# GpSimd makes the first two of the three sums of squares of the pre-norms, between its weight transfers

**Profile.** One profiled execution on the slowest core, in us unless ns is written; L12 is line 12 of the kernel. 1 busy time (PEld: TensorE's weight loads), 2 busy tenths in 40 slices (PEclk: granted clock), 3 DMA queues, 4 the chain that ended last, 5 costly groups with the idle time before them and its releaser, 6 DMA issues.

```text
span 2450.2 us, 44972 instructions; the slowest of 8 cores (2438.8 to 2450.2 us)
## 1 busy us (share of the span) xinstructions
PE 2367.1 (97%) x16660; PEld 1433.2 (58%) x16660; DVE 1106.7 (45%) x2073; ACT 998.8 (41%) x1817; POOL 246.7 (10%) x470
## 2 busy tenths in 40 slices
PE   5899999999999999999999999999998999999998
PEld 4555556665667655556665555665565666555566
DVE  2256551345661446572145664053657206465612
ACT  2444442244452445453244453244535324444422
POOL 1100111111011000011010000100000101001000
PEclk9999999999999999999999999999999999999999
DMA  9686888988568865377656465776544655645462
GB/s 185 102 130 101 124 134 148 157 140 144 107 107 137 184 130 95 59 129 118 101 94 110 72 129 103 121 172 117 100 73 84 115 101 91 109 70 97 75 119 61
DMA packets 77249, 278.43 MB, mean 114 GB/s; under 512 B 8752, under 2 KB 11952, under 8 KB 76976
## 3 DMA queue, kind: packets, MB, share of 16 engines
q0 software_dynamic: 67104, 244.35, 60.8%
q1 hardware_dynamic: 9936, 31.21, 3.9%
HBM read 509.60 MB, written 14.17 MB: 214 GB/s over the span
## 4 chain that ended last, share of the span: by engine, by line
PE 84%; DVE 7%; DMA 5%; issue 3%; ACT 2%; DVEq 0%; POOL 0%; ACTq 0%; POOLq 0%
PE pall L608 84%; DMA wslot<-w_in 3%; DVE big L1127 2%; DMA wslot<-w_ff 2%; DVE hu L1127 2%; DVE att L1127 1%; DVE hu L1161 1%; DVE xT L1127 0%; ACT L977 0%; ACT big L1041 0%; ACT L1039 0%; ACT rstd L977 0%; ACT big L968 0%; DVEq L96 0%; ACT rstd L979 0%
## 5 line engine op out<-in xcount | busy, mean ns | idle before, releaser
L608 PE MATMUL pall<-hu,wslot 128*128 128x384 bf16 (+2 forms) x7776 | 1287.9, 323 | 31.8 <-DMA wslot<-w_in 12.6
L608 PEld LDWEIGHTS pall<-hu,wslot 128*128 128x128 bf16 x7776 | 752.0, 98 | 523.0 <-issue 74.5
L608 PE MATMUL pall<-big,wslot 128*128 128x384 bf16 (+3 forms) x5640 | 895.1, 314 | 3.0 <-DVE big L1127 2.4
L608 PEld LDWEIGHTS pall<-big,wslot 128*128 128x128 bf16 x5640 | 534.0, 98 | 322.0 <-issue 9.1
L1127 DVE TENSOR_TENSOR big<-big 128x384 bf16<-128x384 bf16 (+3 forms) x571 | 247.8, 445 | 411.5 <-ACT big L1041 302.1
L1041 ACT ACTIVATE big<-pall 128x384 bf16<-128x384 f32 (+1 forms) x384 | 177.2, 481 | 244.8 <-PE pall L608 242.7
L1127 DVE TENSOR_TENSOR att<-att,Etab 128x1024 bf16<-128x1024 f32 (+1 forms) x144 | 171.5, 1193 | 121.5 <-ACT att L1055 121.5
L1055 ACT ACTIVATE att<-pall 128x1024 f32<-128x1024 f32 x140 | 143.1, 1022 | 137.6 <-DVE att L1127 72.5
L1127 DVE TENSOR_TENSOR big<-pall,big 128x384 bf16<-128x384 f32 (+1 forms) x288 | 154.0, 542 | 99.3 <-PE pall L608 71.6
L1127 DVE TENSOR_TENSOR hu<-hu,rstd 128x768 f32<-128x768 f32 (+2 forms) x100 | 89.8, 898 | 234.0 <-ACT rstd L979 232.8
L1455 POOL DMA_DIRECT2D wslot<-w_ff x192 | 101.4, 529 | 842.2 <-PE pall L608 841.8
(11 more groups left out here) (97 smaller groups left out, 1026.5 us busy)
## 6 DMA issues: line engine op xcount, KB each, us to landing
wslot<-w_ff POOLq DMA_DIRECT2D x192, 512.0 KB, 10.6
wslot<-w_in POOLq DMA_DIRECT2D x150, 512.0 KB, 10.5
wslot<-w_ada POOLq DMA_DIRECT2D x48, 512.0 KB, 12.3
wslot<-w_brc POOLq DMA_DIRECT2D x24, 512.0 KB, 7.5
wslot<-w_bra POOLq DMA_DIRECT2D x24, 512.0 KB, 6.2
wslot<-w_o POOLq DMA_DIRECT2D x24, 512.0 KB, 6.6
xT<-xin SPq DMA_DIRECT2D x12, 768.0 KB, 11.3
yout<-xT SPq DMA_DIRECT2D x20, 384.0 KB, 12.6
```

What stands on the lines that cost most here:

```text
L608: return pe.e.matmul(out, lhsT=lhsT, rhs=rhs, start=start, stop=stop, **kw)
```

**Timings so far.**

- time, median of 3 (us): 2450.25
- profiled execution: its own time / its span on the slowest core (us): 2451.71 / 2450.2
- the eight cores' spans (us), granted TensorE clock: 2438.8 to 2450.2, 0.994 to 0.996
- TensorE matmul busy: 2367.1 us (97%)
- VectorE busy: 1106.7 us (45%), 2073 instructions
- ScalarE busy: 998.8 us (41%)
- GpSimd busy: 246.7 us (10%), 470 instructions
- DMA queue of the weights, share of the 16 engines: 60.8%
- chain that ended last: PE 84%, DVE 7%, DMA 5%, issue 3%, ACT 2%

**Task.**

```python
def rms_norm(x, g):
    y = x * lax.rsqrt(jnp.mean(x * x, axis=-1, keepdims=True) + RMS_EPS)
    return y * g

h = rms_norm(x, g_pre1) * (1 + sc1) + sh1
proj = h @ w_in                       # conv, q, k, v and gates
...                                   # short convolution, windowed attention, merge
mixed = (g_conv * y_conv + g_attn * y_attn) @ w_o
x = x + ga1 * rms_norm(mixed, g_post1)
h2 = rms_norm(x, g_pre2) * (1 + sc2) + sh2
ff = square(relu(h2 @ w_ff1)) @ w_ff2
x = x + ga2 * rms_norm(ff, g_post2)
```

**Modification.** The first two sums of each pre-norm are made by GpSimd (`e.tensor_tensor`, f32, in place, 48 instructions in all); the third stays on VectorE and waits for GpSimd's second. The sums of "post1" stay on VectorE. GpSimd now walks PLAN too: it makes a sum where the list has it, and issues the next slice's transfer behind the step that uses up the slice in the slot (`used_up`), instead of running through the transfers alone.

```diff
+def used_up(s):
+    if s[0] == "mod":
+        return [("mod", s[1], s[2], i) for i in range(4)]
...
+    if s[0] not in ("dense", "four", "ff2", "v") or TL[s[1]].side == 0:
+        return []
+    head = ("pass", TL[s[1]].group, s[2])
...
+    if s[0] == "ff2":
+        return [head + (W_FF2 + 2 * s[3] + s[4],)]
...
+    p_sum = signal("p_sum")
...
         def summed(which, t, l, i):
             lo = lo_of(which, t, l)
+            by_pool = which != "post1"
+            if by_pool and i < 2:
+                return
             acc = squares(which, t, 0)
             out = square_sums(which, t) if i == 2 else acc
             dve.wait_ge(a_sq, which, t, l, 2 * i + 3)
-            if i:
+            if by_pool:
+                dve.wait_ge(p_sum, which, t, l, 1)
+            elif i:
                 dve.wait_ge(v_norm, "sum", which, t, l, i - 1)
...
     def gpsimd_program(pool):
         e = pool.e
-        for k, key in enumerate(WORDER):
+        issued = {"n": 0}
+        freed = set()
+
+        def next_slice():
+            k = issued["n"]
+            issued["n"] += 1
             if k >= NWSLOT:
                 pool.wait_ge(ps_full, "w", k - NWSLOT)
-            w_here[k % NWSLOT].done(e.dma_start(out=wslot[:, k % NWSLOT, :], in_=wsource(key)), (k,))
+            w_here[k % NWSLOT].done(e.dma_start(out=wslot[:, k % NWSLOT, :], in_=wsource(WORDER[k])), (k,))
...
+        def summed(which, t, l, i):
+            lo = lo_of(which, t, l)
+            acc = squares(which, t, 0)[:, :, lo:T]
+            pool.wait_ge(a_sq, which, t, l, 2 * i + 3)
+            if i:
+                pool.wait_ge(p_sum, which, t, l, i - 1)
+            p_sum.done(e.tensor_tensor(out=acc, in0=acc, in1=squares(which, t, i + 1)[:, :, lo:T], op=ALU.add), (which, t, l, i))
+
+        for _ in range(NWSLOT):
+            next_slice()
+        for s in PLAN:
+            if s[0] == "sum" and s[1] != "post1" and s[4] < 2:
+                summed(*s[1:])
+            freed.update(used_up(s))
+            while issued["n"] < len(WORDER) and WORDER[issued["n"] - NWSLOT] in freed:
+                next_slice()
```

More of the change, by code:

```diff
@@ L388, in weight_order @@
     return out
+def used_up(s):
+    if s[0] == "mod":
+        return [("mod", s[1], s[2], i) for i in range(4)]
+    if s[0] == "h_kv":
+        return [("pass", 0, 0, W_KV)]
+    if s[0] == "kvout":
+        return [("pass", NTILE // 2 - 1, s[1], W_KV)] if s[2] == 2 else []
+    if s[0] == "fin":
+        return [("pass", NTILE // 2 - 1, DEPTH - 1, W_FF2 + 2 * s[1] + s[2])] if s[3] else []
+    if s[0] not in ("dense", "four", "ff2", "v") or TL[s[1]].side == 0:
+        return []
+    head = ("pass", TL[s[1]].group, s[2])
+    if s[0] == "v":
+        return [] if TL[s[1]].has_s or s[1:] == (1, 0) else [head + (W_KV,)]
+    if s[0] == "ff2":
+        return [head + (W_FF2 + 2 * s[3] + s[4],)]
+    tiles = [s[3:]] if s[0] == "dense" else s[3] if s[4] == 1 else []
+    return [head + (slice_of(kind, m)[0],) for kind, m in tiles if kind not in ("k", "v") and slice_of(kind, m)[1] == 1]
 WORDER = weight_order()
@@ L1451, in gpsimd_program @@
         e = pool.e
-        for k, key in enumerate(WORDER):
+        issued = {"n": 0}
[3 more added lines that the diff above has]
+            issued["n"] += 1
             if k >= NWSLOT:
                 pool.wait_ge(ps_full, "w", k - NWSLOT)
-            w_here[k % NWSLOT].done(e.dma_start(out=wslot[:, k % NWSLOT, :], in_=wsource(key)), (k,))
+            w_here[k % NWSLOT].done(e.dma_start(out=wslot[:, k % NWSLOT, :], in_=wsource(WORDER[k])), (k,))
             for l in range(DEPTH):
-                if key == (("pass", 0, 0, W_FF1), ("pass", 2, 0, W_FF1 - 1))[l]:
+                if WORDER[k] == (("pass", 0, 0, W_FF1), ("pass", 2, 0, W_FF1 - 1))[l]:
                     if l > 0:
```

**Estimate beforehand.** The prediction took TensorE to bound the kernel, busy for 2367.1 of 2450.2 us. Its terms, -12 + 5 + 10, came to about +3 us; it forecast 2454 us, range 2438 to 2480.

**After the run.** Change in run time: +1.7%.

With the change the kernel takes 2493.76 us, the median of six executions (lowest 2488.0), against 2449.91 us of before (lowest 2449.46): ratio 1.0173, 95% interval 1.016 to 1.0186. The profiled execution took 2488.0 us; its slowest core, core 3, spans 2486.5 us where the same core spanned 2444.8 us before.

The account below looks back on a forecast made before the run.

Parts of the forecast that it names:

- VectorE's neighbouring steps cost 10 us: VectorE steps near GpSimd's sums: they may be stretched, for which the forecast allowed 10 us more.
- GpSimd's sums take up to 12 us off the path: Pre-norms where TensorE waits: with about ten norms holding it up, moving two sums to GpSimd gains at most some 12 us.
- The sum, -12 + 5 + 10 us: Whole kernel: gain on the path, later weight transfers and stretched VectorE steps together give about +3 us.
- the whole change moves inside about one per cent: TensorE's waits on VectorE's writes to the squares' tile: 25.2 us in 17 places, taken to bound the change's whole effect.
- the rival: Residual steps: VectorE stands still while GpSimd adds, up to 45 us over 48 sums, 2472 us with half on path; even odds.
- The price of an addition: One sum on GpSimd: likely 1.9 us, twice VectorE's 0.95 us, as no row showed GpSimd doing arithmetic.
- 1.9 us fit between two squares 2.8 us apart: Spread norms: squares come about 2.8 us apart, so a GpSimd sum of 1.9 us fits between them.
- up to 2 us come back where the three sums stand together: Norms with adjacent sums (3.07 us, TensorE waiting 2.14 us): GpSimd makes the first two earlier, regaining up to 2 us.
- the transfers behind the sums cost 5 us: GpSimd's list: weight transfers queue behind the sums, adding 5 us to TensorE's 12.6 us of waits on w_in.
- The size of the gain, some 12 us at most: Path in front of TensorE: about ten norms that hold it up give back at most some 12 us.

**Why the prediction was wrong.**

The main cause is the length of GpSimd's additions, which the chain in front of TensorE pays in one of two ways. An addition of 128 x 768 f32 takes GpSimd 1.80 us undisturbed and 1.98 us in the mean, VectorE 0.96 us. While GpSimd reads its operands from SBUF, the on-chip memory in which x, its squares and the residual lie, a VectorE step with two operands there stands still (0.96 us became 2.38 us). 32 of the 48 additions ran beside such steps, those that make the residual in front of a norm; TensorE's waits for the sums of these norms grew by 17.9 us on the profiled core. The other 16 ran beside no such step, two by two and mostly for 3.76 us, in front of the third sum; there TensorE's waits grew by 17.3 us. This core's time grew by 41.7 us in all, 12.3 us of it by a lower clock of TensorE.

Runs show both. With 48 additions on GpSimd that nobody waited for, and all sums still on VectorE, the kernel took 1.8% longer, as much as with the change (1.7%); VectorE's own sums stood still there too, so the equal size is in part chance. With memsets in place of these additions, which read nothing, it took what it took before (ratio 0.9995). With the change and the sums held back until the residual was done, it took 2502.65 and 2503.05 us, though the residual steps grew by only 6.8 us instead of 32.5: the additions' own length costs as much. With the change and additions of a twelfth of the length it was 0.3% faster than before.

- **That VectorE's neighbouring steps cost 10 us** is the first step that failed. The two residual steps (the scaling of a chunk and its addition to x) grew by 32.5 us over the kernel (80.5 to 103.5 and 80.0 to 89.5 us), and TensorE's waits behind them by 17.9 us.
- **That GpSimd's sums take up to 12 us off the path** is the second. All of TensorE's waits for VectorE's writes to the squares' tile rose by 34.5 us on the same core, where the forecast had them fall; 17.3 us of that came at norms where nothing stood still. The forecast gave an addition's own length, 1.9 us, no cost on the path.
- **The sum, -12 + 5 + 10 us**, measured on the core whose time grew by 41.7 us: +17.3 where -12 stood, -2.8 for the transfers, +17.9 for the neighbours, +12.3 for TensorE's clock, which had no term, and -3.0 in other waits. (The forecast's own sum, +3 us, gives 2453 us rather than 2454.)
- **That the whole change moves inside about one per cent, since all of TensorE's waits of this kind are 25.2 us**, failed: waits that exist bound what can be won, not what new waits can cost. The change stayed within 2%, as forecast, but at 1.7% and for another reason than this band. The range, up to 2480 us, did not cover the rival at its full price either, 2450 + 45 us, though that had even odds.
- **The price of an addition**, taken as 1.9 us, held: 1.98 us in the mean.
- **That 1.9 us fit between two squares 2.8 us apart** failed. That gap is not free time on the memory: VectorE makes the next residual step in it. With the addition in the gap, squares begin 3.9 us apart instead of 2.5 and 3.3 us (a pre2 norm of side 1, the second of the two tiles that a core works on at a time).
- **The rival, that VectorE stands still while GpSimd adds, with half of the 48 additions on the path and 2472 us**, was a right mechanism, at even odds. Its price was about right too: 0.95 us for each addition, against 32.5 us for 32 additions, 1.0 us each. It had no price for the own length of the other 16 additions, nor for the clock. That the loss, 44 us by the medians and 42 us by the ratio, comes near 48 times its price (45 us) is chance.
- **That up to 2 us come back where the three sums stand together** (pre2 norms of side 0, the first of the two tiles) did not happen. The last square that they need was there 4.6 us before the first of them began, but in GpSimd's list they stood behind a transfer that waited for TensorE, and then ran one behind the other for 3.76 us; TensorE waited 3.13 us where it had waited 2.14 us, and in three other norms of this kind, where it had waited for no sum, as long.
- **This lateness is no separate cure.** With the sums put right behind their squares those waits vanished, and TensorE waited 3.18 us for the step behind the stretched residual instead; the kernel took 1.8% longer than before. With the sums held back until the residual was done, VectorE's steps there had their 0.96 us again and TensorE waited for the additions themselves; the kernel took 2502.65 and 2503.05 us. Beside the residual the additions delay it, behind it they delay the norm.
- **That the transfers behind the sums cost 5 us** did not show: TensorE's wait for w_in went from 9.5 to 6.7 us on the profiled core, and over the eight cores from 4.3 to 12.6 us before to 5.4 to 9.2 us; with the new order of the transfers and all sums on VectorE the ratio was 1.0005.
- **The size of the gain, some 12 us at most**, was right for additions that take next to no time: 8 us with additions of a twelfth of the length.
- **The rest is TensorE's clock**, for which the forecast had no term. Of the 41.7 us by which core 3 grew, 29.4 us are waits and 12.3 us slower matmuls; the granted clock went from 0.995 to 0.989 of full speed. The windows below are two stretches behind one wait of 3.13 us (it ended at 1472.44) and one behind a wait of 3.15 us (it ended at 1070.08); columns are the stretch, its length, PE busy, granted clock, DMA share and GB/s.

```profile
1472.00:1476.00 4.00, 3.56 (x12) 0.50 1.04 194
1476.00:1480.00 4.00, 4.00 (x19) 0.69 0.62 112
1070.00:1074.00 4.00, 3.92 (x25) 1.00 1.06 163
```

After the one wait TensorE ran at half its clock, 1.2 GHz, for more than four microseconds; after the other at 2.4 GHz through the four microseconds shown. The busy time of the first two windows loses 3.56 x 0.50 + 4.00 x 0.31 = 3.0 us of full speed: a wait may cost about its own length once more, and doesn't always. Why the clock fell after the one and not after the other, no run here tells.

The Trainium skill, "SBUF — State Buffer", section "Who interferes with whom", states that a VectorE instruction with two SBUF inputs contends with a GpSimd instruction that reads SBUF, and not with one that only writes it. The trace agrees on both: 0.96 us became 2.38 us beside an addition, and it stayed 0.96 us in the mean beside memsets. The same skill's "GPSIMD Engine Reference", section 3.1, has a two-input addition of 2048 f32 elements take 1.96 times as long as on VectorE; here, with 768, it is 1.80 us undisturbed against 0.96 us, 1.88 times.

**What to carry to other kernels.**

Work moved to an idle GpSimd isn't moved off VectorE's time if it reads SBUF, the on-chip memory, while VectorE makes two-operand steps there: compare VectorE's neighbouring steps by shape before and after, not its busy share (here 45% and 44%). Price such a move place by place by the length of GpSimd's instruction: where a chain of VectorE's steps runs beside it, by what they stand still (here 1.4 us of an addition of 1.8 to 2.0 us), and where none does, by its own length in front of what waits for the result (here 3.76 us for two). The waits that exist on the path bound the gain, not the loss. Work that waits for ScalarE or VectorE comes late in one in-order list behind a transfer that waits for TensorE; putting it ahead took that wait away here, and won nothing, since the additions then fell beside the residual.

**What the runs showed of the hardware that was not expected.**

- The standing still works both ways and for the whole instruction: VectorE's step begun under an addition ended 0.81 us after the addition did, and GpSimd's addition begun 0.17 us into a VectorE step took 2.46 instead of 1.80 us.
- VectorE's steps with only one operand in SBUF didn't stand still: `hu<-pall,der`, with its other operand in the tile that TensorE writes, took 0.29 us beside the two additions that began at 1878.56 us, and 0.28 to 0.29 us elsewhere.
- An addition whose two operands were the same chunk took GpSimd 1.46 us undisturbed (1.64 us in the row of the side 1 norm), one with two different operands 1.80 us (1.99 us there); why, no run here tells. A memset of the same room took 0.74 us. An addition of a twelfth of the elements took 0.45 us in the mean, 0.33 us in the median.
